# A transformer block on eight cores: the order of the half-size products in the down projection

### What is the reference?

```python
# x: (4, 8192, 1024) float32, D_FF = 4096
h = rmsnorm(x, norm1_g)
p = einsum('bsd,de->bse', h, w_in)             # B | C | x~ | u | v
y_a = B * causal_depthwise_conv(C * x~, conv_w)
y_b = u * spatial_gating(layernorm(v), gmlp_ws, gmlp_bs)
y = concatenate([rmsnorm(y_a), rmsnorm(y_b)])
x = x + einsum('bse,ed->bsd', y, w_out)
h2 = rmsnorm(x, norm2_g)
a = relu(einsum('bsd,df->bsf', h2, w_up))
x = x + einsum('bsf,fd->bsd', a * a, w_down)   # the down projection
return rmsnorm(x, final_g)
```

### What was edited?

P1 and P2 are made for all four column blocks first; then the other five products follow in the two pairs of before. The four banks that hold P1 are left out of the choice of a bank until their pair is done (`held`), so that P2, and then P5 and P3, share the other banks. VectorE's adds follow the same order. The four sums in SM, and where VectorE makes them among its adds, stand as before relative to P1(0), P5(0) and P6(0).

```diff
-            def take(key, b=None):
+            def take(key, b=None, held=()):
                 if b is None:
-                    b = min(range(7), key=lambda i: turn[i])
+                    b = min((i for i in range(7) if i not in held), key=lambda i: turn[i])
...
-                def product(step, mat, j, rhs, bank=None, sums=None):
-                    ps, done = take((step, g, p, j), bank)
+                def product(step, mat, j, rhs, bank=None, sums=None, held=()):
+                    ps, done = take((step, g, p, j), bank, held)
...
+                chains = []
+                q.wait_ge(s_at[0], at_value(a, p, 7))
+                for j in range(4):
+                    product("P1", "B11", j, lambda k: ATY[:, k, :], held=chains)
+                    chains.append(U["P1", g, p, j][0])
+                    product("P2", "B21", j, lambda k: ATY[:, 4 + k, :], held=chains)
                 for pair in ((0, 1), (2, 3)):
-                    q.wait_ge(s_at[0], at_value(a, p, 7))
                     for j in pair:
-                        product("P1", "B11", j, lambda k: ATY[:, k, :])
-                        product("P2", "B21", j, lambda k: ATY[:, 4 + k, :])
-                    for j in pair:
-                        product("P5", "T1", j, lambda k: SM[:, k, :], None, (3, 6))
+                        product("P5", "T1", j, lambda k: SM[:, k, :], None, (3, 6), chains[pair[0]:])
                         product("P6", "T2", j, lambda k: SM[:, 4 + k, :], U["P1", g, p, j][0], (4, 7))
...
             def fast_down(g, p):
                 a, b = 2 * g, 2 * g + 1
-                first = True
+                for j in range(4):
+                    add_x(("P1", g, p, j), a, j)
+                    if j == 0:
+                        sum_acts(g, p, (("S1", 1), ("S2", 1)))
+                    add_x(("P2", g, p, j), a, j)
                 for pair in ((0, 1), (2, 3)):
-                    for j in pair:
-                        add_x(("P1", g, p, j), a, j)
-                        if first:
-                            sum_acts(g, p, (("S1", 1), ("S2", 1)))
-                            first = False
-                        add_x(("P2", g, p, j), a, j)
                     for j in pair:
                         add_x(("P5", g, p, j), b, 4 + j)
                         add_x(("P6", g, p, j), a, 4 + j)
```

### Where does the old version spend its time?

How to read it: one execution, slowest core, us unless ns; L and a number is a source line. 1 busy time by engine, 2 the same in 40 slices (tenths; PEclk the granted TensorE clock), 3 DMA queues, 4 the chain that set the end, 5 groups by cost and what they waited for, 6 DMA issues and landing times.

```text
span 1313.2 us, 20481 instructions; the slowest of 8 cores (1307.9 to 1313.2 us)
## 1 busy us (share of the span) xinstructions
PE 1280.9 (98%) x6359; PEld 588.6 (45%) x6359; DVE 946.5 (72%) x1600; ACT 514.2 (39%) x935; POOL 144.4 (11%) x213
## 2 busy tenths in 40 slices
PE   7899999999999999999999999999999999999997
PEld 5444444444444444444444444444444444444445
DVE  3687777686487877777647977687665787777856
ACT  4424602216364552131646472402346546131133
POOL 1200010120101101111010101120100010201000
PEclk9999999999999999999999999999999999999999
DMA  8992578784744457399293642669748163658203
GB/s 204 159 151 46 109 110 199 116 145 77 183 75 61 101 105 136 81 225 145 65 195 59 126 71 67 111 132 227 123 96 162 33 129 65 123 119 170 56 0 129
DMA packets 84616, 153.78 MB, mean 117 GB/s; under 512 B 4896, under 2 KB 41376, under 8 KB 84512
## 3 DMA queue, kind: packets, MB, share of 16 engines
q0 software_dynamic: 70672, 109.59, 50.0%
q1 hardware_dynamic: 13264, 40.80, 9.8%
q10 hardware_dynamic: 576, 2.10, 0.6%
HBM read 220.10 MB, written 23.07 MB: 185 GB/s over the span
## 4 chain that ended last, share of the span: by engine, by line
PE 79%; DVE 8%; issue 7%; ACT 4%; DMA 2%; DVEq 0%; SPq 0%; ACTq 0%
PE PS L468 33%; PE PS L500 21%; PE PS L338 21%; PE PS L383 2%; DMA X<-xT 2%; DVE YS L825 1%; DVE RL L798 1%; DVE RL L886 1%; DVE ATY L722 1%; ACT ATY L1378 1%; DVE SACC L706 1%; DVE Z L809 1%; DVE YS L838 0%; PE PS L347 0%; ACT SQF L1291 0%
## 5 line engine op out<-in xcount | busy, mean ns | idle before, releaser
L468 PE MATMUL PS<-HT,RING 128*128 128x512 bf16 x2048 | 447.7, 379 | 0.0
L902 DVE TENSOR_TENSOR X<-PS,X 128x512 f32<-128x512 f32 x456 | 306.9, 689 | 94.2 <-PE PS L338 55.6
L1409 ACT ACTIVATE ATY<-RL 128x512 bf16<-128x512 f32 x256 | 157.8, 627 | 480.6 <-DVE RL L924 480.3
L468 PEld LDWEIGHTS PS<-HT,RING 128*128 128x128 bf16 x2048 | 200.3, 98 | 241.0
L924 DVE SCALAR_TENSOR_TENSOR RL<-PS,RSF 128x512 f32<-128x512 f32 x256 | 175.7, 690 | 148.0 <-PE PS L468 118.1
L338 PE MATMUL PS<-HT,RING 128*128 128x512 bf16 x1024 | 230.8, 381 | 7.8 <-DVE YS L838 5.2
L338 PE MATMUL PS<-ATY,RING 128*128 128x512 bf16 (+1 forms) x1088 | 226.3, 366 | 1.5 <-DVE ATY L722 1.5
L500 PE MATMUL PS<-YS,RING 128*128 128x512 bf16 x768 | 172.0, 379 | 4.5 <-DVE X L902 3.0
L338 PEld LDWEIGHTS PS<-ATY,RING 128*128 128x128 bf16 x1088 | 105.9, 98 | 116.0 <-issue 3.7
L338 PEld LDWEIGHTS PS<-HT,RING 128*128 128x128 bf16 x1024 | 97.5, 98 | 124.8 <-issue 11.3
L500 PE MATMUL PS<-ATY,RING 128*128 128x512 bf16 x576 | 130.2, 379 | 0.0
(11 more groups left out here) (122 smaller groups left out, 720.7 us busy)
## 6 DMA issues: line engine op xcount, KB each, us to landing
RING<-w_up POOLq DMA_DIRECT2D x64, 512.0 KB, 12.1
RING<-w_down POOLq DMA_DIRECT2D x55, 512.0 KB, 9.1
RING<-tsum POOLq DMA_DIRECT2D x36, 512.0 KB, 9.1
X<-xT SPq DMA_DIRECT2D x32, 512.0 KB, 13.7
RING<-w_in POOLq DMA_DIRECT2D x32, 512.0 KB, 13.4
oT<-X SPq DMA_DIRECT2D x28, 512.0 KB, 6.6
RING<-w_out POOLq DMA_DIRECT2D x16, 512.0 KB, 23.6
tsum<-RING SPq DMA_DIRECT2D x12, 512.0 KB, 4.2
```

The costliest lines, as they stand in the source:

```text
L468: ins = e.matmul(ps[:, :], lhsT=weight(m // 2, ("up", p), k, fc * 128), rhs=HT[:, hm, k, :], start=k == 0, stop=k == 7)
L902: e.tensor_tensor(out=X[m % 3][:, dc, :], in0=ps[:, :], in1=X[m % 3][:, dc, :], op=ALU.add).then_inc(done, 1)
L1409: e.activation(out=ATY[:, hm * 8 + fc, :], in_=RL[r % 4][:, :], func=AF.Square).then_inc(s_at[hm], 1)
```

### How long did it take before?

| | |
|---|---|
| time, median of 3 (lowest to highest) | 1315.24 us (1313.96 to 1315.59) |
| profiled execution: its time | 1314.8 us |
| its span (slowest core) | 1313.2 us |
| granted TensorE clock, by core | 0.995 to 0.998 |
| TensorE busy | 1280.9 us (98%) |
| VectorE busy | 946.5 us (72%) |
| ScalarE busy | 514.2 us (39%) |
| the chain of waits that ended last | TensorE 79%, VectorE 8%, issue 7%, ScalarE 4% |
| matmuls of the seven products (L500) | 768 on sums, 576 on plain activations |
| adds of a bank to X (L902) | 456, 689 ns each |

### Faster or slower?

The edit hardly moved the run time (-0.43%).

| | before | after |
|---|---|---|
| time, median (lowest to highest), 6 runs each | 1315.41 us (1313.96 to 1316.56) | 1310.32 us (1308.11 to 1365.62) |
| ratio after to before, 95% interval | | 0.9957 (0.9944 to 0.9971) |
| profiled execution: its time | 1314.8 us | 1311.2 us |
| its span (slowest core) | 1313.2 us | 1309.7 us |
| granted TensorE clock, by core | 0.995 to 0.998 | 0.994 to 0.997 |

The kernel became faster by 0.43%, 5.7 us by the ratio and 5.1 by the medians.

What follows compares the result with a forecast made beforehand. The prediction took TensorE as the limit in the down projection, losing time only where it catches up with VectorE: 1315.2 - 3.7 - 0.9 = 1310.6 us, 8 in 10 between 1308.3 and 1314.0.

Steps and rivals of the forecast that it cites:

- 4.6 us won: Whole kernel: the gain forecast for the twelve stages, 3.7 us after the first stage and 0.9 us in it.
- 0.37 us are lost so: Down projection: four products ahead of P7 took 3.82 us instead of 3.45, as P7 waits for P6's add.
- The head start is 0.85 us: Before the first P5: four plain products take 3.45 us, VectorE's four adds 2.6, so VectorE gains 0.85 before P7 asks.
- 3.7 us in the stages after the first: Later stages: waits for adds without the first stage's 0.81, plus 0.17 unnamed for each of nine, hold 3.7 us.
- 0.9 us in the first stage: Very first stage: of 2.3 us lost, 0.9 is won; P2 of block 3 and P5 of block 0 wait about 1.4.
- It arrives in the time: Whole kernel: the products are on the chain of waits, so the summed gains come off 1315.2 us, giving 1310.6.
- The way to the other side: All twelve stages: with four banks held, P2 and P5 wait about 1 us, giving 1323 us; slower by over 0.2%: 0.08.

### Why was the prediction right?

The main cause: in the kernel before, TensorE stood still in each of the twelve stages (one for each group and each fast part of the down projection) for adds and sums of a VectorE that enters the stage late; making eight plain products first lets VectorE catch up, and the twelve stages fell from 296.9 to 291.9 us. The forecast was 1310.6 us, with 4.6 us won; the kernel took 1310.32. That the two are 0.3 us apart is in part luck: the stages alone gave 4.97 us and not 4.6, the rest of the kernel 0.66 that was not forecast, and five of the six executions of the kernel after lie between 1308.11 and 1311.20 us.

- *P7, which is accumulated on the bank that holds P6, waits for P6's add, and 0.37 us are lost so.* Right, and shown: with TensorE's order left as it was, and VectorE adding P6 ahead of P5 in the first pair, the stages after the first fell from 24.53 to 24.17 us and the kernel was as fast as with the change (ratio to before 0.9958, interval 0.9943 to 0.9973). The wait itself has to be there: the add needs what the bank held before P7 is put on top. The Trainium skill, on the page "PSUM — Partial Sum Buffer", section "PSUM bank collisions raise a hardware error", adds that two engines may not touch a bank in the same partitions at the same time. No run here shows what would happen without the wait.
- *The head start is 0.85 us, more than the 0.37 missing.* The inequality held, the size was too large. The second of two adds to the same block of X, the tile that collects the result, waits for the first, 0.18 us more: nine adds took 6.06 us, where 8 x 0.60 + 0.69 = 5.49 would do. So one more column block in front gives 2 x 0.863 - 1.20 - 0.18 = 0.35 us, and the two more of the change 0.70. Both tests fit this: with P1 and P2 of three blocks in front, not four, most stages came to 24.20 us, 0.03 over a stage without a wait, for the 0.02 that 0.37 - 0.35 leaves; with 1.20 us more work on VectorE they came to 25.07, 0.90 more, for the 0.87 that 1.20 - (0.70 - 0.37) gives.
- *3.7 us in the stages after the first.* Too small: 4.29. The nine stages of groups 1 to 3 gave 3.6, near what the nine waits were summed to, but two stages of the first group each lost 0.34 that the view of waits puts down to nothing; they show only in the start times. It is the same wait for P6's add: with the exchanged adds these two stages fell to 24.17 us as well. A row of waits is a lower bound.
- *0.9 us in the first stage: 2.3 lost before, 1.4 after, as P2 of the last block and P5 wait for banks.* Too large: 0.68. The two waits for banks came as forecast, 0.73 and 0.74 by start times, 1.47 in all. But behind them P7 still waits for P6's add, 0.39 for two blocks, which the forecast put at nothing, so 1.85 was lost after (26.02 - 24.17). Before, it was 2.53 and not 2.3 (26.70 - 24.17): the wait for the sum S1 cost 1.49 by start times, where the row calls 1.33 a wait, and the next block's P7 0.07.
- *It arrives in the time.* Right: from the first product to the end, the mean of eight cores fell by 5.6 us, 4.97 of it in the stages.
- *The way to the other side: held banks make P2 and P5 wait in all twelve stages.* It did not happen, except in the first, but it is near: 0.30 us were to spare. With 1.20 us more lag per stage, P5 waited 0.31 us for its bank and P7 for P6's add, and two runs took 1319.85 and 1321.21 us, above the kernel before.

Left open: 0.45 of the 0.66 us won outside the stages. The weights of B11 and B21 leave the ring sooner with the change; but the view of waits names no wait of TensorE for a weight in either profile, and the gain was the same with the exchanged adds, which leave TensorE's order and the ring as they were.

### What carries over to other kernels?

Where one engine makes and another takes away, and the taker enters a stage late, look for the first step that depends on the taker, and count in start times by how much the taker is late for it: here 0.37 us. Independent work put ahead of that step pays by what the taker gains per piece (0.35 us for two products), and once the shortfall is covered, more of it brings nothing. Here the taker's own order did as well: adding first the bank that is needed first gave the same 0.4% with no bank held. And a stop can cost more than its own length: with 1.20 us more work on VectorE, three of eight cores fell to 1.2 GHz behind two waits on VectorE (granted clock 0.51 to 0.55 over the next stretch), which cost them 1.3 us beyond the waits.

### What did the runs show of the hardware?

A dependent add on VectorE costs more than an independent one. In a row of independent adds of 128x512 from PSUM, one follows the other after 0.60 us although each shows 0.69, so they overlap; an add that waits for the one before it comes 0.79 behind it. In the row of nine in the kernel after, P2 of the first block and P1 of the second start at 488.09 and 488.69, and P2 of the second, which adds to the same block of X as that P1, at 489.48, 0.79 later; the add behind it starts at 490.09, after 0.61:

```profile
488.09 1.28 DVE L904 TENSOR_TENSOR X<-PS,X 128x512 f32<-128x512 f32 x2
489.48 1.29 DVE L904 TENSOR_TENSOR X<-PS,X 128x512 f32<-128x512 f32 x2
```

The Trainium skill, on the page "VectorE: DVE Perf Modes", section "The DRAIN you can't avoid", reports that a row of eight copies took the same time with a semaphore after each as with one after the last only. The independent adds here agree: each of them raises a semaphore, and 0.60 us is their pace all the same. What costs is a next add that waits on it: nine adds with three such pairs took 6.06 us for 5.49 without, 0.19 for each.

P7 began 0.25 to 0.26 us behind the end of the add that freed its bank in most stages of groups 1 to 3 before (491.30 to 491.56) and with 1.20 us more work on VectorE (495.91 to 496.16), but 0.15 behind it in group 0 (224.68 to 224.83); what makes the difference is not known.
